# Five norms: three squares go straight to TensorE, the mean is squared before it is copied, and weight splits move behind the last sums of a projection

## The chip, the cores and the metric

The kernel runs on the 8 cores of one Trainium2 chip. Each core has five engines that run their own instruction streams and meet at semaphores: TensorE (PE, matmuls; PEld is its loading of weights), VectorE (DVE), ScalarE (ACT), GpSimd (POOL) and SyncE (SP), which issues the DMA transfers of the weights. The metric is device microseconds of the slowest core. The cores exchange nothing: each computes its own 128 tokens, and for the causal parts the 32 tokens in front of them, from its own copy of the weights.

## What is computed

A trunk of two layers over 1024 tokens and a width of 1024. Every one of its four sub-layers ends in the same way, and the convolution module has a norm of its own inside:

```python
def layer_norm(x, g, b, eps=1e-5):
    mu = jnp.mean(xf, axis=-1, keepdims=True)
    var = jnp.mean(jnp.square(xf - mu), axis=-1, keepdims=True)
    y = (xf - mu) * lax.rsqrt(var + eps)
    return y * g + b

# layer 0: y = hybrid_mixer(x)   (gated MLP and sparse attention, then the projection w_out)
# layer 1: y = conv_module(x)    (conv_in, gate, depthwise conv of 31 taps, layer_norm, silu, conv_out)
x = layer_norm(ALPHA * x + y, ...)
f = (silu(x @ w_gate) * (x @ w_up)) @ w_down          # 1024 -> 2816 -> 1024
x = layer_norm(ALPHA * x + f, ...)
```

That makes five norms in the program, numbered e = 0 to 4: after w_out (0), after the first FFN's down0 (1), inside the convolution module (2), after conv_out (3), and after down1 (4), which is the last work of the kernel.

## The kernel before

Channels lie on the 128 partitions, so a vector of 1024 channels is 8 tiles (KT = 8) of 128 partitions by the core's tokens: 160 (128 and the 32 in front) up to the convolution, 128 from there on. Weights are fp32 in memory. Each piece of 128 by 1024 is loaded into one of nine raw buffers (w_raw, late_raw), ScalarE rounds it to fp32r (w_hi, L389), VectorE subtracts this from the raw piece and keeps the rest as bf16 (w_lo, L398; this is called a split below), and a projection is a matmul with w_hi on both parts of the activations (L629) and one with w_lo (L636). SyncE loads the next piece into a raw buffer as soon as the split has freed it (L449).

The order of splits is written out ahead: linear_ahead[s] says how many pieces must be rounded and split when the sums of step s are made, and upto(n, engine) works off the stream up to there. So a split stands in VectorE's stream between the sums of two output tiles.

The function outputs(name) closes a projection. For each of its 8 output tiles m, VectorE first works off its splits, then adds the two halves of the product to the residual (L1483 and L1488, with a bias L1485; this last one signals sum_done), prepares the next tile of the residual (L1494), and from m = 3 on adds the square of tile m - 2 to sq_sum (square_sum, L1430). ScalarE squares each tile (L1142). All values are shifted by the first tile's mean to keep the sums small.

The norm's statistics are made by TensorE: matmuls with a matrix of 1/1024 (mean_w) sum over the partitions and give the result to all of them. norm_share (L780) adds tile k to the mean in bank 6; norm_squares adds, in bank 7, sq_sum (L789), which holds the squares of tiles 0 to 5, then the square of tile 6 (L791), then, behind the last share of the mean, the square of tile 7 (L794). Then ScalarE copies the mean (L1147) and squares it (L1148), VectorE subtracts it from the sum of squares (the variance, L1456), ScalarE takes the root (L1150), VectorE the reciprocal (L1460). VectorE centers the tiles (L1440) and scales them (L1445), ScalarE applies gain and bias (L1161 to fp32r, L1162 in fp32), VectorE forms the rest of the split of the activations (L1451). While the chain runs, TensorE does groups of 8 matmuls on an identity that serve only to keep it busy (stay_busy, L505).

The second FFN's first products start at once for six tiles (AT_ONCE); their w_hi and w_lo pieces 1 to 6 must be ready in turn. For each pair of tiles VectorE sums gate and up (L1565), multiplies (L1573), and splits two further pieces.

## Time and profile before

| | |
|---|---|
| median of 3 runs | 586.47 us (584.74, 586.47, 599.45) |
| the profiled execution's own time | 585.28 us |
| its span, slowest core (core 3) | 582.5 us |
| spans of the eight cores | 579.7 to 582.5 us |
| busy: PE, DVE, ACT, POOL | 523.5, 446.2, 370.6, 59.8 us |
| mean granted clock, core by core | 0.96 to 0.979 |

The span goes from the first to the last instruction of a core. A busy share is an average over stages with different limits, so it does not say what a change in one stage is worth. The chain of waits is followed back from the last instruction to whatever released it. In a timeline each row is a start, a duration, the engine, the line, the operation with its output and inputs, and in brackets how long the engine had stood idle and who released it. Instructions of one engine overlap a little: the step from start to start is shorter than the duration. An fp32 matmul appears as two instructions.

### The profile page before, as it was taken

The numbers are of one execution on the slowest core, as the hardware profiler recorded it, in microseconds if no ns is written. First come the engines' busy times: TensorE is split into PE (matmuls) and PEld (weight loads), VectorE is DVE, ScalarE is ACT, GpSimd is POOL, SyncE is SP. The second block draws the span as 40 slices with busy tenths as digits, with TensorE's granted clock in tenths as the row PEclk, the third lists the DMA queues.
The fourth block names the chain that finished last, engine by engine and source line by source line (L and its number), as shares of the span: only waits on it lengthen the run. The fifth ranks groups of instructions, "written<-read, shape, count | busy, mean of one in ns | idle before, by whom it ended". The sixth has DMA issues, their size and how long they took to land.

```text
span 582.5 us, 11679 instructions; the slowest of 8 cores (579.7 to 582.5 us)
## 1 busy us (share of the span) xinstructions
PE 523.5 (90%) x4436; PEld 459.9 (79%) x4436; DVE 446.2 (77%) x902; ACT 370.6 (64%) x699; POOL 59.8 (10%) x120
## 2 busy tenths in 40 slices
PE   5999999969888997999998997899798699997994
PEld 3657897746566686999998997898788699997993
DVE  2654403586887588899996997799986889999695
ACT  3453414578667656798885857624437589898773
POOL 5100000231000170200005001002001010000000
PEclk8799999999998998999999998999899799999898
DMA  8880466788121086599998794352441639999961
GB/s 236 227 280 1 146 128 132 163 143 232 38 55 55 1 250 221 160 299 339 330 301 249 230 321 160 109 167 88 145 145 38 181 113 311 338 343 308 324 183 36
DMA packets 39843, 109.61 MB, mean 188 GB/s; under 512 B 3667, under 2 KB 14803, under 8 KB 39619
## 3 DMA queue, kind: packets, MB, share of 16 engines
q1 hardware_dynamic: 39040, 106.41, 60.1%
q0 software_dynamic: 640, 2.09, 1.4%
q8 instruction: 35, 0.57, 0.4%
q10 hardware_dynamic: 108, 0.38, 0.2%
q14 instruction: 20, 0.16, 0.1%
HBM read 108.26 MB, written 0.60 MB: 187 GB/s over the span
## 4 chain that ended last, share of the span: by engine, by line
PE 55%; DVE 25%; issue 9%; ACT 7%; DMA 3%; SPq 0%; POOL 0%; DVEq 0%; ACTq 0%
PE ps L629 19%; PE ps L636 9%; DVE w_lo L398 8%; PE ps L537 5%; PE ps L563 4%; PE ps L827 3%; PE ps L742 3%; ACT w_hi L389 3%; PE ps L545 2%; PE ps L728 2%; PE ps L569 2%; DMA w_raw<-in_x_t 2%; DMA w_raw<-in_weights 1%; DVE late_lo L398 1%; PE ps L587 1%
## 5 line engine op out<-in xcount | busy, mean ns | idle before, releaser
L398 DVE TENSOR_TENSOR w_lo<-w_raw,w_hi 128x1024 bf16<-128x1024 f32 x81 | 98.5, 1233 | 18.8 <-ACT w_hi L389 18.4
L389 ACT CAST w_hi<-w_raw 128x1024 fp32r<-128x1024 f32 (+1 forms) x85 | 86.4, 1035 | 13.4 <-DMA w_raw<-in_weights 8.6
L398 DVE TENSOR_TENSOR w_lo<-late_raw,w_hi 128x1024 bf16<-128x1024 f32 x75 | 90.9, 1222 | 4.8 <-ACT w_hi L389 4.6
L629 PE MATMUL ps<-act_r,w_hi 128*128 128x320 f32 (+1 forms) x480 | 86.7, 321 | 3.1 <-DVE q_f L1291 2.0
L389 ACT CAST w_hi<-late_raw 128x1024 fp32r<-128x1024 f32 x75 | 77.3, 1041 | 4.4 <-PE ps L636 4.4
L629 PEld LDWEIGHTS ps<-act_r,w_hi 128*128 128x128 f32 (+1 forms) x480 | 72.2, 190 | 4.2 <-DVE q_f L1291 2.4
L629 PE MATMUL ps<-act_r_m,w_hi 128*128 128x256 f32 x352 | 53.8, 294 | 2.0 <-DVE act_r_m L1451 2.0
L629 PE MATMUL ps<-h_r,w_hi 128*128 128x320 f32 (+1 forms) x304 | 48.1, 310 | 5.1 <-ACT w_hi L389 4.4
L629 PEld LDWEIGHTS ps<-h_r,w_hi 128*128 128x128 f32 x304 | 43.8, 199 | 6.4 <-ACT w_hi L389 5.4
L629 PEld LDWEIGHTS ps<-act_r_m,w_hi 128*128 128x128 f32 x352 | 46.6, 193 | 2.5 <-issue 2.3
L636 PE MATMUL ps<-act_b,w_lo 128*128 128x160 bf16 (+1 forms) x480 | 42.4, 234 | 2.7 <-DVE w_lo L398 2.7
L1664 POOL TENSOR_SCALAR_AFFINE_SELECT diag<-cols 128x512 f32<-128x512 f32 (+1 forms) x36 | 27.1, 791 | 163.8 <-PE ps L636 70.7
L636 PEld LDWEIGHTS ps<-act_b,w_lo 128*128 128x128 bf16 (+1 forms) x480 | 32.0, 98 | 8.4 <-DVE w_lo L398 3.2
L827 PE MATMUL ps<-conv_x,diag 128*128 128x128 f32 x274 | 34.9, 290 | 4.2 <-issue 4.2
L537 PE MATMUL ps<-x_r,w_hi 128*128 128x512 f32 (+1 forms) x128 | 33.7, 418 | 5.3 <-DVE x_r L395 3.1
L827 PEld LDWEIGHTS ps<-conv_x,diag 128*128 128x128 f32 x274 | 33.9, 205 | 4.6 <-issue 4.5
L537 PEld LDWEIGHTS ps<-x_r,w_hi 128*128 128x128 f32 x128 | 25.0, 205 | 15.1 <-DVE x_r L395 6.9
L742 PE MATMUL ps<-probs_t,v_sel_win 128*64 128x128 f32 x256 | 24.1, 295 | 5.8 <-ACT probs_t L1082 3.1
L505 PE MATMUL ps<-ident_b 128*128 128x128 bf16 x272 | 23.0, 247 | 5.6 <-DVE rstd L1456 2.7
L1142 ACT ACTIVATE square<-res 128x160 f32<-128x160 f32 (+1 forms) x32 | 10.3, 323 | 27.3 <-DVE res L1488 20.5
L636 PE MATMUL ps<-act_b_m,w_lo 128*128 128x128 bf16 x352 | 26.4, 221 | 0.0
L505 PEld LDWEIGHTS ps<-ident_b 128*128 128x128 bf16 x272 | 20.2, 113 | 7.7 <-DVE rstd L1456 3.7
(244 smaller groups left out, 1021.0 us busy)
## 6 DMA issues: line engine op xcount, KB each, us to landing
w_raw<-in_weights SPq DMA_DIRECT2D x94, 512.0 KB, 6.3
late_raw<-in_weights SPq DMA_DIRECT2D x88, 512.0 KB, 6.6
w_raw<-in_x_t SPq DMA_DIRECT2D x8, 512.0 KB, 5.9
nbias<-bias_scratch SPq DMA_DIRECT2D x6, 512.0 KB, 13.1
w<-in_w SPq DMA_DIRECT2D x1, 1024.0 KB, 10.1
nbias_late<-bias_scratch SPq DMA_DIRECT2D x2, 512.0 KB, 18.4
nbias<-bias_scratch SPq DMA_DIRECT2D x8, 112.0 KB, 9.3
res<-in_x_own POOLq DMA_DIRECT2D x1, 640.0 KB, 8.6
```

The lines of the kernel that those rows point to most:

```text
L389: nc.scalar.copy(out, raw).then_inc(hi_done, 1)
L398: e.tensor_tensor(lo_part(c, 0, c.cols), raw, hi_part(c, 0, c.cols), ALU.subtract).then_inc(c.lo[0], 1)
L505: nc.tensor.matmul(ps[:, b, 0:P], ident_b[:], ident_b[:], start=True, stop=True)
L537: nc.tensor.matmul(ps[:, banks[h], 0:n], hi_part(c, k * P, (k + 1) * P), x_r[:, x, k, t0 + h * n:t0 + (h + 1) * n], start=(k == 0 and x == ...
L545: last = nc.tensor.matmul(ps[:, banks[h], 0:n], lo_part(c, k * P, (k + 1) * P), x_b[:, k, t0 + h * n:t0 + (h + 1) * n], start=False, stop= ...
L563: nc.tensor.matmul(out, x_r[:, x, k, t * P:(t + 1) * P], hi_part(c, *cut), start=(k == 0 and x == 0), stop=False)
L569: last = nc.tensor.matmul(out, x_b[:, k, t * P:(t + 1) * P], lo_part(c, *cut), start=False, stop=(k == KT - 1))
L629: nc.tensor.matmul(ps[0:m, b, 0:2 * t], hi_part(c, o_, o_ + m), x(k)[0], start=(k == 0), stop=False)
L636: last = nc.tensor.matmul(ps[0:m, b, 0:t], lo_part(c, o_, o_ + m), x(k)[1], start=False, stop=(k == tiles - 1))
L742: last = nc.tensor.matmul(ps[at % 2 * DH:(at % 2 + 1) * DH, b, 0:P], v, probs_t[0:w, gi % 3, j * P:(j + 1) * P], start=(at < 2), stop=(at ...
L827: last = nc.tensor.matmul(taps_sum(c), diag[c][:, j, :], conv_x[:, c, CONV_W - 1 - j:CONV_W - 1 - j + TM], start=(j == 0), stop=(j == PE_T ...
L1664: last = nc.gpsimd.affine_select(out=diag[c][:, at:at + n, :], in_=cols[:, t0:t0 + n].unsqueeze(2).broadcast_to([P, n, P]), compare_op=ALU ...
```

## The change

TensorE now takes the squares of tiles 5, 6 and 7 directly, and sq_sum holds tiles 0 to 4; so VectorE makes one addition less in each norm. ScalarE squares the mean first, into rstd, and copies it afterwards. VectorE forms the variance first and then centers three tiles; the order of centering behind the reciprocal is shifted by one. In outputs(name), held bounds the splits that are made between the sums: for w_out and conv_out no split is made in front of the last two sums, for down0 one split less in front of the last one. At most one of the splits held back is made between the last sum and the norm; conv_out's second is left to the place behind the norm.

```diff
--- before.py
+++ after.py
@@ -785,10 +785,11 @@
 
             t = NORM_T[e]
             bank(7, (ln_var, e + 1))
-            pe.wait_ge(ln_sqsum, (KT - 3) * (e + 1))
+            pe.wait_ge(ln_sqsum, (KT - 4) * (e + 1))
             nc.tensor.matmul(ps[:, 7, 0:t], mean_w[:], sq_sum[:, 0:t], start=True, stop=False)
-            pe.wait_ge(ln_sq, KT * e + KT - 1)
-            nc.tensor.matmul(ps[:, 7, 0:t], mean_w[:], square[:, KT - 2, 0:t], start=False, stop=False)
+            for k in (KT - 3, KT - 2):
+                pe.wait_ge(ln_sq, KT * e + k + 1)
+                nc.tensor.matmul(ps[:, 7, 0:t], mean_w[:], square[:, k, 0:t], start=False, stop=False)
             norm_share(e, KT - 1)
             pe.wait_ge(ln_sq, KT * (e + 1))
             nc.tensor.matmul(ps[:, 7, 0:t], mean_w[:], square[:, KT - 1, 0:t], start=False, stop=True).then_inc(ln_sums, 1)
@@ -1144,8 +1145,8 @@
         def norm(e):
             t = NORM_T[e]
             act.wait_ge(ln_sums, 2 * e + 1)
+            nc.scalar.activation(rstd[:, 0:t], ps[:, 6, 0:t], ACT.Square).then_inc(ln_mean, 1)
             nc.scalar.copy(mean[:, 0:t], ps[:, 6, 0:t]).then_inc(ln_mean, 1)
-            nc.scalar.activation(rstd[:, 0:t], ps[:, 6, 0:t], ACT.Square).then_inc(ln_mean, 1)
             act.wait_ge(ln_var, e + 1)
             nc.scalar.activation(rstd[:, 0:t], rstd[:, 0:t], ACT.Sqrt, bias=eps[:]).then_inc(ln_sd, 1)
             if e < 4:
@@ -1426,7 +1427,7 @@
             t = NORM_T[e]
             dve.wait_ge(ln_sq, KT * e + k + 1)
             if k > 1:
-                dve.wait_ge(ln_sqsum, (KT - 3) * e + k - 1)
+                dve.wait_ge(ln_sqsum, (KT - 4) * e + k - 1)
             nc.vector.tensor_tensor(sq_sum[:, 0:t], square[:, 0, 0:t] if k == 1 else sq_sum[:, 0:t], square[:, k, 0:t],
                                     ALU.add).then_inc(ln_sqsum, 1)
 
@@ -1449,12 +1450,10 @@
                 dve.wait_ge(ln_hi, KT * e + k + 1)
                 dve.wait_ge(ln_y, KT * e + k + 1)
                 nc.vector.tensor_tensor(act_hl(t)[:, k, 1, :], y, act_hl(t)[:, k, 0, :], ALU.subtract).then_inc(ln_lo, 1)
-            centered(0)
-
-            dve.wait_ge(ln_mean, 2 * e + 2)
             dve.wait_ge(ln_sums, 2 * e + 2)
             nc.vector.tensor_tensor(rstd[:, 0:t], ps[:, 7, 0:t], rstd[:, 0:t], ALU.subtract).then_inc(ln_var, 1)
-            for k in range(1, 4):
+            dve.wait_ge(ln_mean, 2 * e + 2)
+            for k in range(3):
                 centered(k)
             dve.wait_ge(ln_sd, e + 1)
             nc.vector.reciprocal(rstd[:, 0:t], rstd[:, 0:t]).then_inc(ln_rstd, 1)
@@ -1462,8 +1461,8 @@
             for k in range(KT + 2):
                 if k < KT:
                     scaled(k)
-                if k + 4 < KT:
-                    centered(k + 4)
+                if k + 3 < KT:
+                    centered(k + 3)
                 if k >= 2 and e < 4:
                     parts(k - 2)
             if e < 4:
@@ -1471,8 +1470,9 @@
 
         def outputs(name):
             t, e = tokens(name), NORM_OF[name]
+            held = linear_ahead[STEP[name, KT - 3]] if name.endswith("_out") else linear_ahead[STEP[name, KT - 1]] - (name == "down0")
             for m in range(KT):
-                upto(linear_ahead[STEP[name, m]], dve)
+                upto(min(linear_ahead[STEP[name, m]], held), dve)
                 s, x = STEP[name, m], res[:, m, 0:t]
                 other, got = ps[:, lin_bank[name, m], t:2 * t], ps[:, lin_bank[name, m], 0:t]
                 dve.wait_ge(lin_full, s + 1)
@@ -1493,8 +1493,9 @@
                     x = res[:, m + 1, 0:t]
                     nc.vector.scalar_tensor_tensor(out=x, in0=x, scalar=ALPHA, in1=shift[:, 0:t],
                                                    op0=ALU.mult, op1=ALU.subtract).then_inc(ln_pre, 1)
-                if m >= 3:
+                if 3 <= m < KT - 1:
                     square_sum(e, m - 2)
+            upto(min(linear_ahead[STEP[name, KT - 1]], held + 1), dve)
             norm(e)
 
         def convolution(c, *between):
@@ -1546,7 +1547,7 @@
 
                     convolution(c, *[lambda: glu(c + 1)] * (c + 1 < KT), *[lambda: sums(c + 2)] * (c + 2 < KT))
                     upto(conv_ahead(c, 4), dve)
-                    if c >= 3:
+                    if 3 <= c < KT - 1:
                         square_sum(2, c - 2)
                 norm(2)
                 outputs("conv_out")
```

VectorE at w_out's last three sums, and the start of the norm. Before:

```order
L1430 TENSOR_TENSOR sq_sum<-sq_sum,square 128x160
L398 TENSOR_TENSOR w_lo<-late_raw,w_hi 128x1024
L1483 TENSOR_TENSOR res<-res,ps 128x160
L1488 TENSOR_TENSOR res<-res,ps 128x160
L1494 SCALAR_TENSOR_TENSOR res<-res,shift 128x160
L1430 TENSOR_TENSOR sq_sum<-sq_sum,square 128x160
L1483 TENSOR_TENSOR res<-res,ps 128x160
L1488 TENSOR_TENSOR res<-res,ps 128x160
L1430 TENSOR_TENSOR sq_sum<-sq_sum,square 128x160
L1440 TENSOR_TENSOR res<-res,mean 128x160
L1456 TENSOR_TENSOR rstd<-ps,rstd 128x160
```

After:

```order
L1431 TENSOR_TENSOR sq_sum<-sq_sum,square 128x160
L1483 TENSOR_TENSOR res<-res,ps 128x160
L1488 TENSOR_TENSOR res<-res,ps 128x160
L1494 SCALAR_TENSOR_TENSOR res<-res,shift 128x160
L1431 TENSOR_TENSOR sq_sum<-sq_sum,square 128x160
L1483 TENSOR_TENSOR res<-res,ps 128x160
L1488 TENSOR_TENSOR res<-res,ps 128x160
L398 TENSOR_TENSOR w_lo<-late_raw,w_hi 128x1024
L1454 TENSOR_TENSOR rstd<-ps,rstd 128x160
```

Of the splits (L398) the one in front of tile 6 has gone behind tile 7's sum, one addition to sq_sum and one centering (L1440) ahead of the variance are gone.

VectorE at the second FFN's start, from the last rests of the activations (act_r_m) to the first two pairs. Before:

```order
L1451 TENSOR_TENSOR act_r_m<-res,act_r_m 128x128 x3
L398 TENSOR_TENSOR w_lo<-late_raw,w_hi 128x1024
L398 TENSOR_TENSOR w_lo<-w_raw,w_hi 128x1024 x2
L1565 TENSOR_TENSOR sum_f<-ps,half 128x2x128
L1573 TENSOR_TENSOR h_f<-sum_f,silu_f 128x128
```

After:

```order
L1452 TENSOR_TENSOR act_r_m<-res,act_r_m 128x128 x3
L398 TENSOR_TENSOR w_lo<-late_raw,w_hi 128x1024 x2
L398 TENSOR_TENSOR w_lo<-w_raw,w_hi 128x1024 x2
L1566 TENSOR_TENSOR sum_f<-ps,half 128x2x128
L1574 TENSOR_TENSOR h_f<-sum_f,silu_f 128x128
```

One split that stood in front of conv_out's last sum now stands in front of the FFN's first pair sum (L1565, now L1566).

TensorE at w_out's norm. Before:

```order
L780 MATMUL ps<-res,mean_w 128x160 x2
L789 MATMUL ps<-sq_sum,mean_w 128x160
L791 MATMUL ps<-square,mean_w 128x160
L780 MATMUL ps<-res,mean_w 128x160
L794 MATMUL ps<-square,mean_w 128x160
L505 MATMUL ps<-ident_b 128x128 x32
```

After:

```order
L780 MATMUL ps<-res,mean_w 128x160 x2
L789 MATMUL ps<-sq_sum,mean_w 128x160
L792 MATMUL ps<-square,mean_w 128x160 x2
L780 MATMUL ps<-res,mean_w 128x160
L795 MATMUL ps<-square,mean_w 128x160
L505 MATMUL ps<-ident_b 128x128 x32
```

The squares taken directly ahead of the last share (L780) are two instead of one.

## Rows read from the trace of the kernel before

**Rows 1.** The page: the chain that ended last, by engine.

```profile
PE 55%; DVE 25%; issue 9%; ACT 7%; DMA 3%; SPq 0%; POOL 0%; DVEq 0%; ACTq 0%
```

**Rows 2.** Timeline, last norm: start us, us, engine, line, operation, out<-in, count, [idle before <-releaser].

```profile
571.94 0.66 PE L780 MATMUL ps<-res,mean_w 128*128 128x128 f32 x4
...
572.46 0.29 DVE L1488 TENSOR_TENSOR res<-res,ps 128x128 f32<-128x128 f32 x1
572.66 0.28 DVE L1430 TENSOR_TENSOR sq_sum<-sq_sum,square 128x128 f32<-128x128 f32 x1
...
573.10 0.46 PE L789 MATMUL ps<-sq_sum,mean_w 128*128 128x128 f32 x2 [0.50 <-DVE sq_sum L1430]
...
573.62 0.39 PE L780 MATMUL ps<-res,mean_w 128*128 128x128 f32 x2
...
573.84 0.39 PE L794 MATMUL ps<-square,mean_w 128*128 128x128 f32 x2
574.04 0.27 ACT L1147 COPY mean<-ps 128x128 f32<-128x128 f32 x1 [0.95 <-PE ps L780]
...
574.54 0.28 DVE L1456 TENSOR_TENSOR rstd<-ps,rstd 128x128 f32<-128x128 f32 x1
```

**Rows 3.** Timeline, tail of w_out and its norm.

```profile
221.14 1.22 DVE L398 TENSOR_TENSOR w_lo<-late_raw,w_hi 128x1024 bf16<-128x1024 f32 x1
222.28 0.32 DVE L1483 TENSOR_TENSOR res<-res,ps 128x160 f32<-128x160 f32 x1
...
223.69 0.32 DVE L1488 TENSOR_TENSOR res<-res,ps 128x160 f32<-128x160 f32 x1
...
226.04 0.32 DVE L1456 TENSOR_TENSOR rstd<-ps,rstd 128x160 f32<-128x160 f32 x1
```

**Rows 4.** Timeline, the convolution's norm, TensorE.

```profile
430.79 1.95 PE L505 MATMUL ps<-ident_b 128*128 128x128 bf16 x32
...
432.74 0.46 PE L789 MATMUL ps<-sq_sum,mean_w 128*128 128x128 f32 x2
```

**Rows 5.** Timeline, tail of conv_out and its norm.

```profile
457.15 0.81 PE L636 MATMUL ps<-act_b_m,w_lo 128*128 128x128 bf16 x8
...
459.94 0.35 DVE L1485 SCALAR_TENSOR_TENSOR res<-ps,cols,res 128x128 f32<-128x128 f32 x1
...
461.34 0.63 PE L780 MATMUL ps<-res,mean_w 128*128 128x128 f32 x2
...
461.76 0.63 PE L794 MATMUL ps<-square,mean_w 128*128 128x128 f32 x2
...
462.51 0.28 DVE L1456 TENSOR_TENSOR rstd<-ps,rstd 128x128 f32<-128x128 f32 x1
```

**Rows 6.** Timeline, VectorE at the second FFN's start.

```profile
475.12 0.41 DVE L1565 TENSOR_TENSOR sum_f<-ps,half 128x256 f32<-128x256 f32 x1
...
476.85 1.23 DVE L398 TENSOR_TENSOR w_lo<-w_raw,w_hi 128x1024 bf16<-128x1024 f32 x1 [0.64 <-ACT w_hi L389]
```

**Rows 7.** Window 476.85 to 533.00: PE, PEld, DVE, ACT, POOL busy, clock, DMA, GB/s.

```profile
476.85:533.00 56.15, 56.15 (x601) 53.00 (x598) 56.15 (x84) 50.62 (x94) 0.00 (x0) 1.00 0.98 323
```

**Rows 8.** DMA issues, 476 to 572 us: operation, count, KB each, median us to landing.

```profile
late_raw<-in_weights SPq DMA_DIRECT2D x28, 512.0 KB, 7.3
```

**Rows 9.** TensorE behind down0's norm, core 3.

```profile
358.00 0.95 PE L629 MATMUL ps<-act_r,w_hi 128*128 128x320 f32 x4 [1.10 <-DVE act_r L1451]
...
366.66 2.39 PE L636 MATMUL ps<-act_b,w_lo 128*128 128x160 bf16 x32
```

**Rows 10.** The same, core 0.

```profile
357.63 0.82 PE L629 MATMUL ps<-act_r,w_hi 128*128 128x320 f32 x4 [1.10 <-DVE act_r L1451]
...
364.74 2.39 PE L636 MATMUL ps<-act_b,w_lo 128*128 128x160 bf16 x32
```

**Rows 11.** Window 358 to 362: us, TensorE busy, granted clock, DMA share, GB/s; core 3.

```profile
358.00:362.00 4.00, 4.00 (x17) 0.57 0.01 2
```

**Rows 12.** The same window, core 0.

```profile
358.00:362.00 4.00, 4.00 (x30) 1.00 0.00 0
```

## The prediction

> **What bounds the kernel now.** I read the page's chain of waits first: of the 582.5 us of the span, TensorE holds 55% in it, VectorE 25% and ScalarE 7% [rows 1]. So this is a kernel of stages: TensorE runs the long projections, and between them stands a norm in which the engines take turns. The change touches only the five norms and the few VectorE instructions ahead of them, so the timeline of each norm's turn matters, not the shares of the whole.
>
> The last norm shows the turn undisturbed [rows 2]. The last sum of the residual starts at 572.46 and ends at 572.75. Then VectorE adds one more square to sq_sum (572.66 to 572.94), and only then, at 573.10, TensorE starts the sum of squares. The share of the mean that was ready at 572.75 stands behind it and one more square, and starts at 573.62. ScalarE copies the mean at 574.04 (0.27 us), then squares it, and VectorE forms the variance at 574.54. Nothing else runs: from 572.75 to 574.54, 1.8 us pass in series.
>
> In front of w_out's norm VectorE is the late one: it starts a weight split at 221.14, the sum behind it at 222.28 without any wait in brackets, and the variance at 226.04 [rows 3]. So one split holds VectorE for 1.14 us, start to start. conv_out's tail is the same with a split ahead of each of its last sums [rows 5].
>
> **The change, part by part.**
>
> *Squares on TensorE, mean squared first.* sq_sum is complete one tile earlier, so TensorE can take it and two squares before the last sum arrives. In the last norm one matmul of this size follows the other in 0.22 us (573.62 to 573.84; each is two instructions in the trace). Two shares run ahead of sq_sum from 571.94. Five steps, for these two, sq_sum and two squares, bring the last share to 573.1; by its data it could start at 572.75 plus the 0.16 us that lay between sq_sum's end and 573.10, so at 572.9. I take 573.1, 0.5 us earlier than now. The square of the mean then starts in the place of the copy, at 573.5, ends at 573.8 if it takes what the copy takes, and the variance follows at 573.85: 0.7 us earlier than 574.54. The later copy is hidden behind the variance. After the reciprocal five instead of four tiles are centered between the scalings; in four norms ScalarE paces these with two activations for each tile, in the last one each of VectorE's pairs matches one of ScalarE's, and I set off 0.05 us there. The added matmul is 0.22 us of TensorE and lies in front of the last sum, where TensorE waits anyway; without that cover it costs its 0.22 us. That gives 0.65 us for the last norm, 0.7 for down0's.
>
> *The convolution's norm.* There 32 matmuls that keep TensorE busy run from 430.79 to 432.74, and sq_sum's matmul starts in that same instant [rows 4]. TensorE is therefore late by itself, the added matmul stands ahead of the share, and its 0.22 us eats most of what squaring first gives. I take 0.05; the ends are 0.7 and a loss of 0.2.
>
> *w_out's tail.* One split leaves the place ahead of the last but one sum: both last sums come 1.14 us earlier. It now stands between the last sum and the variance. The sum's row of before starts 2.35 us ahead of the variance, at 223.69, and moves to 222.55; the split occupies VectorE from 222.8 to 223.9, and the variance could start at 226.04 - 1.14 - 0.7 = 224.2, so it is covered by 0.3 us; without the cover it costs the difference. Gain 1.14 + 0.7 = 1.84. down0's split moves the same way, from a place where VectorE waited for TensorE anyway: 0 there, and covered behind.
>
> *conv_out's tail.* Two splits leave. Sum 7 could come 2.28 us earlier, but it needs TensorE's last product, which ends at 457.15 + 0.81 = 457.96; so the last sum moves from 459.94 to about 458.35, by 1.6. Here TensorE ran at its lower clock, 0.42 us for a step (461.34 to 461.76) instead of 0.22, so the shares, sq_sum and two squares fill TensorE until 459.9, and the last share moves from 461.34 by 1.45 us only. The variance moves with it: 1.45.
>
> *One of those two splits is only put off.* It now runs after the norm, in front of the FFN. There VectorE issues its first pair sum at 475.12 and, after 0.64 us of waiting for ScalarE, the split at 476.85 [rows 6]; that wait hangs on the pair sum through silu and the next cast, so a split more ahead of the sum moves all of it by 1.14. From 476.85 to 533.00 VectorE is busy 56.15 us of 56.15 [rows 7]: this half of the FFN has no room to take it back. Loss 1.14. The ends are 0 (if the wait absorbed it) and 1.14 plus one transfer: a load that used to be issued before the norm now comes after it, when transfers of 512 KB take 7.3 us to land and queue on one another [rows 8]. At 323 GB/s one more is 1.6 us. ScalarE waited for no landing in this stretch, so I take 0 for it.
>
> *Clock.* At the first products behind down0's norm, core 3 goes through the fp32r phase in 366.66 - 358.00 = 8.66 us, core 0 in 364.74 - 357.63 = 7.11 [rows 9, 10]: from 358 to 362 the first had a granted clock of 0.57, most of it at the 1.2 GHz level, the second 1.00, the 2.4 GHz level [rows 11, 12]. TensorE had stood nearly still for the norm in both. That is 1.55 us by luck, and the change shifts when such a stretch falls. I set 0 and keep plus and minus 1.55 as bounds. The Trainium skill, "TensorE: Matmul & The Clock Gate", section "Why this matters for your kernels", would have idle gaps between bursts of matmuls kept short, since an idle engine falls to the lower clock. By that rule alone the 0.7 us less of standing still would bring core 3 to core 0's time; core 0, with the same gap, shows that this case does not hang on the gap alone.
>
> **Sum.** 1.84 (w_out) + 0.7 (down0) + 0.05 (convolution) + 1.45 (conv_out) - 1.14 (split put off) + 0.65 (last norm) = 3.55 us, 0.6%. The cores do not wait for one another, and each has this chain. Against the profiled execution's own 585.28 us this gives 581.7. That execution lies 1.2 us under the median of the three shown, 586.47, so by that median it would be 582.9. I take 582.2, between.
>
> **Rivals.**
> *A: the gain is given back by the put-off work.* The split costs 1.14, the late load 1.6 more, because transfers are already back to back, and TensorE's step in the convolution's norm 0.2. For it: VectorE has no idle time there. Against: no cast waited for a landing. Left: 3.55 - 1.6 - 0.25 = 1.7 us, so about 583.6 on the profiled execution's scale. 20%.
> *B: more than the sum.* The earlier norms keep TensorE's clock up behind down0 (1.55) and in conv_out's tail, where at full clock the last share would follow the sum and 2.28 + 0.7 instead of 1.45 would be won (1.5 more). For it: core 0. Against: where a core is as core 0, there is nothing to win behind down0, and the slowest core counts. 3.55 + 3.05 = 6.6 us: 578.7. The rule named above points this way, with an amount that only these rows give. 20%.
> *C: slower than before.* The low clock of w_out's norm now falls in an idle stretch, and moves onto the first products of the next stage, as it already does behind down0. Three stages (the FFN's two beginnings and the convolution's) at 1.55 us each are 4.65, with the late load 6.25; the sum turns to 2.7 us slower, 588.0. It decides for slower when two of the three stretches and the load come together, that is 3.1 + 1.6 against 3.55. For it: core 3 shows the price. Against: it has to fall badly three times on the slowest core. 10%.
> *D: the gain is there in the trace and gone in the time,* since the slowest core is another one with another place of its low clock: within 1 us of before. 10%.
>
> **How the numbers follow.** The forecast has 40%, and its own range is 581.0 to 583.5. Executions before lie from 584.7 to 586.5 apart from one at 599.45, so 1 us either way has to be added on both sides of the cases: B's lower end gives 577.7, D and half of C the upper, 587.0. The predicted time is 582.2, the range 577.7 to 587.0. With 2% (11.7 us) as about what a measurement of this kernel can tell from no change, no case reaches it in either direction: within 2% 0.95, faster by over 2% 0.02, slower by over 2% 0.03.
>
> **What would show it.** In the new trace: sq_sum's matmul starts before the last sum in four norms, and the variance about 1.1 us after the last sum's end instead of 1.8. In w_out's tail no split between the last three sums, and the split behind them ends before the variance starts. In the convolution's norm nothing is won. At the second FFN's start four splits in a row, the pair sum 1.1 us later against the end of conv_out's norm, and a wait of TensorE there. It would be wrong if ScalarE began to wait for landings in the second FFN, if the variance waited for the moved split, or if the granted clock behind w_out's norm fell to half.

## The result

The changed kernel takes 580.76 us in the median of 4 runs (580.55 to 581.64). The kernel before took 584.74 and 586.47 us beside it; an execution in which the cores of one or both halves of the chip show a lower granted clock and the time is some per cent longer (599.45 and 615.08 us here) is left out of this ratio and of every ratio and comparison below. The ratio is 0.9911, with a 95% interval from 0.9894 to 0.9928: about 0.9% faster, 5.2 us of 585.6. The forecast was 582.2 us, 1.4 us too slow.

The page of the changed kernel, slowest core (core 2); the last line is the chain that ended last, as in [rows 1]:

```profile
span 578.6 us, 11686 instructions; the slowest of 8 cores (575.8 to 578.6 us)
...
PE 523.1 (90%) x4443; PEld 460.2 (80%) x4446; DVE 446.7 (77%) x897; ACT 370.4 (64%) x699; POOL 59.5 (10%) x120
...
PE 56%; DVE 24%; issue 9%; ACT 8%; DMA 3%; SPq 0%; POOL 0%; ACTq 0%; DVEq 0%
```

Busy times are the old ones within 0.5 us, and the chain too: no engine's total shrank by more than that, and the gain lies in shorter turns between engines. So the profile is read stage by stage, at the starts of marked instructions on VectorE, on all eight cores. These are means over the cores, so that they add up. A sum's start is the start of its last addition (L1488), but conv_out's first sum is taken from its first operation on:

| from start to start | before | after | won | forecast |
|---|---|---|---|---|
| kernel's start to w_out's last sum | 223.72 | 222.27 | 1.45 | 1.14 |
| last sum to w_out's variance | 2.51 | 1.58 | 0.93 | 0.70 |
| variance to first FFN's first pair sum | 13.32 | 14.28 | -0.96 | 0 |
| to down0's last sum | 111.99 | 111.99 | 0 | 0 |
| last sum to down0's variance | 2.36 | 1.66 | 0.70 | 0.70 |
| variance to the convolution's variance | 79.53 | 78.74 | 0.79 | 0.05 |
| to conv_out's first sum | 10.50 | 10.52 | -0.02 | 0 |
| conv_out's first to its last sum | 15.26 | 13.57 | 1.69 | with the next: |
| last sum to conv_out's variance | 2.41 | 1.77 | 0.64 | 1.45 |
| variance to second FFN's first pair sum | 12.61 | 13.76 | -1.15 | -1.14 |
| to down1's last sum | 97.44 | 97.51 | -0.07 | 0 |
| last sum to last variance | 2.08 | 1.38 | 0.70 | 0.65 |
| variance to the end | 7.90 | 7.92 | -0.02 | (in the 0.65) |
| whole span | 581.64 | 576.96 | 4.68 | 3.55 |

The last norm of the changed kernel, to be laid beside [rows 2] (start, duration, engine, line, operation, count, idle before and its releaser):

```profile
569.29 0.39 PE L789 MATMUL ps<-sq_sum,mean_w 128*128 128x128 f32 x2
569.32 0.29 DVE L1488 TENSOR_TENSOR res<-res,ps 128x128 f32<-128x128 f32 x1
...
569.52 0.61 PE L792 MATMUL ps<-square,mean_w 128*128 128x128 f32 x4
...
569.97 0.39 PE L780 MATMUL ps<-res,mean_w 128*128 128x128 f32 x2
...
570.39 0.28 ACT L1148 ACTIVATE rstd<-ps 128x128 f32<-128x128 f32 x1 [0.44 <-PE ps L780]
570.56 0.26 ACT L1149 COPY mean<-ps 128x128 f32<-128x128 f32 x1
570.70 0.29 DVE L1454 TENSOR_TENSOR rstd<-ps,rstd 128x128 f32<-128x128 f32 x1 [1.09 <-ACT rstd L1148]
```

sq_sum's matmul now starts 0.03 us ahead of the last sum, not 0.64 us behind its start. The last share starts at 569.97, 0.65 us behind the last sum's start, where it was 1.16; ScalarE squares first; and the variance stands at 1.38 us instead of 2.08.

w_out's tail, to be laid beside [rows 3]:

```profile
222.38 0.32 DVE L1483 TENSOR_TENSOR res<-res,ps 128x160 f32<-128x160 f32 x1
...
222.73 0.32 DVE L1488 TENSOR_TENSOR res<-res,ps 128x160 f32<-128x160 f32 x1
...
222.97 1.22 DVE L398 TENSOR_TENSOR w_lo<-late_raw,w_hi 128x1024 bf16<-128x1024 f32 x1
...
223.98 0.30 ACT L1148 ACTIVATE rstd<-ps 128x160 f32<-128x160 f32 x1 [0.55 <-PE ps L780]
...
224.32 0.33 DVE L1454 TENSOR_TENSOR rstd<-ps,rstd 128x160 f32<-128x160 f32 x1
```

The split behind the last sum ends at 224.19. The variance needed ScalarE's square, which ended at 224.28. So the split is covered, by 0.1 us and not by the 0.3 that I had worked out.

conv_out's tail, to be laid beside [rows 5], and VectorE at the second FFN's start, beside [rows 6]:

```profile
454.57 1.08 PE L636 MATMUL ps<-act_b_m,w_lo 128*128 128x128 bf16 x8
...
456.01 0.35 DVE L1485 SCALAR_TENSOR_TENSOR res<-ps,cols,res 128x128 f32<-128x128 f32 x1
...
456.28 1.21 DVE L398 TENSOR_TENSOR w_lo<-late_raw,w_hi 128x1024 bf16<-128x1024 f32 x1
...
457.66 0.39 PE L780 MATMUL ps<-res,mean_w 128*128 128x128 f32 x2
```

```profile
467.61 2.35 DVE L398 TENSOR_TENSOR w_lo<-late_raw,w_hi 128x1024 bf16<-128x1024 f32 x2
469.88 2.35 DVE L398 TENSOR_TENSOR w_lo<-w_raw,w_hi 128x1024 bf16<-128x1024 f32 x2
472.15 0.41 DVE L1566 TENSOR_TENSOR sum_f<-ps,half 128x256 f32<-128x256 f32 x1
...
473.87 1.22 DVE L398 TENSOR_TENSOR w_lo<-w_raw,w_hi 128x1024 bf16<-128x1024 f32 x1 [0.65 <-ACT w_hi L389]
```

On this core TensorE was at its lower clock in conv_out's tail. Its two shares, sq_sum and two squares fill it from 455.44 on, and the last share (457.66) starts 1.65 us behind the last sum's start; the variance follows 2.38 us behind it (458.39). On five of the eight cores it follows after 1.40. At the FFN's start four splits stand in a row (two rows of two), and the wait of 0.65 us for ScalarE is still there behind the pair sum: the split was not absorbed. TensorE, which had no idle time around the pair sum before, now waits for it, as forecast:

```profile
472.61 1.21 PE L629 MATMUL ps<-act_r_m,w_hi 128*128 128x256 f32 x8 [0.84 <-DVE sum_f L1566]
```

The forecast had the clock at nothing. These are windows of TensorE: busy time, granted clock, DMA share, GB/s. The first of each pair runs from 2 us ahead of w_out's variance to 2.2 behind it, the second covers the first FFN's first products, 4.2 to 8.2 us behind the variance. Before, core 3:

```profile
224.04:228.24 4.20, 3.21 (x25) 0.66 0.90 328
230.24:234.24 4.00, 3.89 (x26) 1.00 0.00 0
```

After, core 2, and then core 3:

```profile
222.32:226.52 4.20, 2.97 (x29) 1.00 1.04 365
228.52:232.52 4.00, 3.89 (x16) 0.57 0.06 24
```

```profile
221.71:225.91 4.20, 2.98 (x29) 1.00 0.84 281
227.91:231.91 4.00, 3.89 (x27) 1.00 0.00 0
```

Before, seven of the eight cores had the lower clock inside the norm, where TensorE only waits and fills, and all eight were back at full clock, 2.4 GHz, for the first products. After, all eight go through the norm at full clock, and five fall mostly to the 1.2 GHz level at the first products. Those five take 14.85 us from variance to pair sum, the other three 13.3. Core 3 of the changed kernel did the same 17 and 16 matmuls in the norm as core 2 (in the 2.2 us behind the variance and the 2 us after these) and kept its clock.

### The profile page after: what moved, and what is told of

The parts are those of the page before. It is cut to its first block, busy times and chain, and to the rows that moved or that the text cites. A ratio compares the mean times of both kernels' runs of the same rounds, so it can differ in the third digit from the quotient of the medians.

```text
span 578.6 us, 11686 instructions; the slowest of 8 cores (575.8 to 578.6 us)
## 1 busy us (share of the span) xinstructions
PE 523.1 (90%) x4443; PEld 460.2 (80%) x4446; DVE 446.7 (77%) x897; ACT 370.4 (64%) x699; POOL 59.5 (10%) x120
## 4 chain that ended last, share of the span: by engine, by line
PE 56%; DVE 24%; issue 9%; ACT 8%; DMA 3%; SPq 0%; POOL 0%; ACTq 0%; DVEq 0%
PE ps L629 20%; PE ps L636 9%; DVE w_lo L398 8%; PE ps L537 5%; PE ps L563 4%; PE ps L828 3%; PE ps L742 3%; ACT w_hi L389 3%; PE ps L545 2%; PE ps L728 2%; PE ps L569 2%; PE ps L780 2%; DMA w_raw<-in_x_t 1%; DMA w_raw<-in_weights 1%; PE ps L587 1%
## 5 line engine op out<-in xcount | busy, mean ns | idle before, releaser
L398 DVE TENSOR_TENSOR w_lo<-w_raw,w_hi 128x1024 bf16<-128x1024 f32 x81 | 98.5, 1233 | 18.4 <-ACT w_hi L389 18.0
L398 DVE TENSOR_TENSOR w_lo<-late_raw,w_hi 128x1024 bf16<-128x1024 f32 x75 | 90.8, 1221 | 4.8 <-ACT w_hi L389 4.6
L505 PE MATMUL ps<-ident_b 128*128 128x128 bf16 x272 | 21.7, 236 | 7.3 <-DVE rstd L1454 2.3
L505 PEld LDWEIGHTS ps<-ident_b 128*128 128x128 bf16 x272 | 18.6, 107 | 9.5 <-DVE rstd L1454 3.0
```

Of the source, the lines that this page charges most:

```text
L398: e.tensor_tensor(lo_part(c, 0, c.cols), raw, hi_part(c, 0, c.cols), ALU.subtract).then_inc(c.lo[0], 1)
L505: nc.tensor.matmul(ps[:, b, 0:P], ident_b[:], ident_b[:], start=True, stop=True)
```

## The experiments

Each group below had the kernel before on its chip. Beside e1 to e4 that took 586.66 us, beside e5 to e8 586.24, beside e12 to e14 586.10. Beside e9 to e11 it took 603.79 us and gives no measure, so those three are compared with each other alone. "Cores low" are those that take 14.8 us or more from w_out's variance to the first pair sum.

**The parts alone.** e1 has the norms' edits without held; e2 has held on the old norms; e3 has only the three squares (ScalarE copies first, VectorE centers first); e4 only the order.

```diff
# e1: the splits as before
-            held = linear_ahead[STEP[name, KT - 3]] if name.endswith("_out") else ...
-                upto(min(linear_ahead[STEP[name, m]], held), dve)
+                upto(linear_ahead[STEP[name, m]], dve)
-            upto(min(linear_ahead[STEP[name, KT - 1]], held + 1), dve)
```

> Only the norm part of the change: three squares straight to TensorE, the mean squared first, the variance ahead of the centering. The weight splits stay where they were. Theory P (the parts add up, each in its own place): from the last sum to the variance 1.4 to 1.7 us instead of 2.4 in every output norm, about 0.3 us in the convolution's norm, nothing lost at the second FFN's start (12.6 us from conv_out's variance to the first pair sum, as before), about 3 us in all. Rival Q (the norm part only pays because the splits have left VectorE): from the last sum to the variance less than 0.4 us is won in w_out and conv_out. Rival R (the clock decides): the steps change as P says, but FFN 0's start takes 1.5 us more on several cores, and the total is under 2 us.

> Only the move of the weight splits (held); squares, order of the mean and of the variance as before. Theory P: w_out's last sum 1.14 us earlier, conv_out's sums 1.6 to 2.2 us earlier, 1.14 us lost between conv_out's variance and the second FFN's first pair sum (13.75 instead of 12.6), from the last sum to the variance unchanged at 2.36, total about 2 us. Rival Q: the split behind the last sum delays the variance, so that the last sum to the variance grows by some tenths. Rival S (the put-off split is absorbed by VectorE's wait for ScalarE): 12.6 us, as before.

> The norm part without its order: TensorE takes three squares and VectorE adds one less, but ScalarE still copies the mean first and VectorE centers one tile ahead of the variance. Theory P: of the 0.70 us that an output norm gains from the last sum to the variance, 0.5 come from here (the last share is no longer behind sq_sum and a square), in the convolution's norm nothing or a loss of 0.1 to 0.2, because TensorE is late there by its own 32 matmuls. Rival T: the order gives the most and this gives 0.2.

> The order alone: ScalarE squares the mean first, VectorE forms the variance first and then centers three tiles; squares as before. Theory P: 0.2 us for each norm, the convolution's too, 1 us in all, about what 3 rounds can just tell. Rival T: 0.5 for each. Rival U: the variance is bound by the last square's matmul, not by the mean, and the order gives nothing.

| | median us | ratio, 95% | last sum to variance: w_out, down0, conv_out, down1 | conv_out's sums | cores low |
|---|---|---|---|---|---|
| e1 norms | 582.77 | 0.9937 [0.9917, 0.9957] | 1.58, 1.66, 1.34, 1.38 | 15.25 | 0 |
| e2 splits | 583.27 | 0.9937 [0.9912, 0.9962] | 2.36, 2.36, 2.15, 2.08 | 12.99 | 0 |
| e3 squares | 583.03 | 0.9935 [0.9909, 0.9960] | 1.81, 1.88, 1.59, 1.58 | 15.25 | 0 |
| e4 order | 586.23 | 1.0000 [0.9982, 1.0019] | 2.54, 2.13, 2.65, 1.89 | 15.25 | 0 |

(Medians over the cores.) In the last norm the three squares are worth 2.08 - 1.58 = 0.50 us and the order 2.08 - 1.89 = 0.19; together 0.69, of the 0.70 of the changed kernel. They add, and down0 says the same (0.48 and 0.23 of 0.70). e4 as a whole comes to nothing in the time, where 1 us had been expected. Five of its cores take 80.3 us from down0's variance to the convolution's, as three did in the kernel before, and behind w_out only two of its cores show the 0.23 us that the order gives (2.13); the other six, at the lower clock there, take 2.47 to 2.83. In e2 conv_out's sums win 2.27 us, a little more than the 1.6 to 2.2 expected.

In e1 to e4 and in the kernel before no core is low at the first FFN, in the changed kernel five are: it takes both parts together. e1 and e2 win 3.9 and 3.4 us by their medians; the changed kernel's 5.2 are 2.1 less than their sum. The five low cores' 1.53 us would be most of that, but the intervals of the three ratios together are as wide as the difference, so this account is argued and not shown.

**Is it the standing still?** e5 fills more of the norm: 16 instead of 8 matmuls on the identity behind the root, 18 behind the first scaled tile. e13 fills less: 1 instead of 8 behind root, reciprocal and first scaled tile. e14 is the changed kernel as the measure of e12 and e13.

```diff
# e5
-                for step in ((ln_var, e + 1), (ln_sd, e + 1), (ln_rstd, e + 1), (ln_t, KT * e + 1)):
+                for step, n in (((ln_var, e + 1), BUSY), ((ln_sd, e + 1), 2 * BUSY), ((ln_rstd, e + 1), BUSY),
+                                ((ln_t, KT * e + 1), 2 * BUSY + 2)):
-                    stay_busy(7, BUSY)
+                    stay_busy(7, n)
# e13
-                    stay_busy(7, BUSY)
+                    stay_busy(7, BUSY if step[0] is ln_var else 1)
```

> The changed kernel with more of the matmuls that only keep TensorE busy: behind the root 16 instead of 8, behind the first scaled tile 18 instead of 8, in the four norms that have them; they fit into the time in which TensorE stood still. In the changed kernel five of eight cores lose 1.53 us at the first FFN's start by a low granted clock, in the kernel before three cores lost it behind down0. Theory G (the standing still of TensorE ahead of the first products decides): from w_out's variance to the first pair sum 13.3 us on all eight cores, no core with a low clock behind down0, about 1.5 us less for the slowest core. Theory L (where a core stands in time when its norm comes decides, the filling does not reach it): still 14.85 on some cores, total as the changed kernel's. Rival H: the added matmuls are in the way and the first product starts later.

> The changed kernel with one filling product instead of 8 behind the root, the reciprocal and the first scaled tile of each norm; behind the variance the 8 stay. Theory (how long TensorE stands still ahead of the first products of the next stage sets on how many cores the clock falls there): 14.8 us from w_out's variance to the first FFN's first pair sum on all eight cores (five of eight in the changed kernel, none of eight with more filling), over the convolution's norm 80.3 us on all eight, variance of the third norm to the first pair sum 13.8 to 15.3 us, median 1.5 to 4 us over the changed kernel beside it. Rival (the five cores are a matter of the moment and not of the filling): three to five of eight cores at 14.8 us, and a median within 1 us of the changed kernel.

> The changed kernel unaltered, on the chip of the two others of this call, as their measure. 580.8 us median, between 580.3 and 581.6; 14.85 us from w_out's variance to the first FFN's first pair sum on two to five cores, 13.3 us on the others; variance of the third norm to the first pair sum 13.75 us on those that keep the clock.

Measured: e5 580.39 us, ratio 0.9900 [0.9866, 0.9934]; e13 586.32 us, 1.0018 [0.9999, 1.0037]; e14 580.81 us, 0.9922 [0.9904, 0.9939]. Cores low: none in e5, 6 in e14, all eight in e13, where the step takes 14.85 to 15.86 us. Over the convolution's norm e13's cores need 80.2 to 81.2 us, e14's 78.7 to 78.8 on seven of eight. e13's 5.5 us over e14 are more than the 1.5 to 4 expected; from the convolution's variance to conv_out's first sum its cores also take 1.0 to 1.25 us longer, which the expectation does not name. The same two windows in e13, core 2:

```profile
221.37:225.57 4.20, 2.58 (x22) 1.00 0.82 275
227.57:231.57 4.00, 3.80 (x15) 0.58 0.00 0
```

TensorE's idle times ahead of the first product (in brackets) are 1.01 and 1.67 us in e13, core 0, where the changed kernel has 0.62 and 1.10:

```profile
227.91 0.59 PE L505 MATMUL ps<-ident_b 128*128 128x128 bf16 x2 [1.01 <-DVE rstd L1459]
230.17 0.61 PE L629 MATMUL ps<-act_r,late_hi 128*128 128x320 f32 x1 [1.67 <-DVE act_r L1452]
```

```profile
226.98 1.07 PE L505 MATMUL ps<-ident_b 128*128 128x128 bf16 x16 [0.62 <-DVE rstd L1459]
229.15 0.38 PE L629 MATMUL ps<-act_r,late_hi 128*128 128x320 f32 x1 [1.10 <-DVE act_r L1452]
```

So within the changed kernel the filling sets how many cores fall: 0 of 8 with more, then 5, 3 and 6 of 8 in three profiles as it is, and 8 of 8 with less. e6, e7, e8, e10 and e11 below have the same code up to there and show 1, 3, 2, 3 and 4. That the moment alone decides has fallen. The changed kernel lies at the edge, where some cores fall and some do not. Whether it is the number of matmuls or the length of the idle times that counts is not separated, since e5 and e13 alter both. Nor is the filling all of it: the kernel before and e1 to e4 have the changed kernel's groups of 8 and no low core among 40 at the first FFN, and behind down0's norm, with the same idle times of 0.62 and 1.10 us, three cores of the kernel before fell and none of the changed kernel. The 21 filling matmuls a norm that e13 leaves out are worth 5.5 us here (586.32 against 580.81), as much as the whole change. But e5's extra filling did not shorten the time measurably: its second FFN took 98.0 us or more on six cores, where the changed kernel has three of those.

**conv_out alone.** e6 keeps conv_out's splits as they were, e7 gives the put-off split to GpSimd while the norm begins, e8 gives four of the FFN's splits (up1, tiles 5, 9, 13 and 17) to GpSimd.

```diff
# e6
-            held = linear_ahead[STEP[name, KT - 3]] if name.endswith("_out") else ...
+            held = linear_ahead[STEP[name, KT - 3]] if name == "w_out" else ...
# e7
-            on_pool = weights < 2 or item in (("gates", 0), ("u", 2))
+            on_pool = weights < 2 or item in (("gates", 0), ("u", 2), ("up1", 1))
...
         norm_casts(2)
+        upto(after(("up1", 1)), pool)
         norm_casts(3)
```

> The changed kernel, but conv_out keeps its splits between the last sums as before; w_out and down0 as changed. Theory P: conv_out's sums take 15.25 us from the first to the last as before instead of 13.0 to 14.0, and from the variance to the first pair sum 12.6 instead of 13.75, so 0.5 to 1.1 us are lost against the changed kernel on a core at full clock. Rival V (the put-off split costs all that its place gives): as fast as the changed kernel within 0.3 us.

> The changed kernel, with the split that was put off behind conv_out's norm (up1, tile 1) given to GpSimd, which makes it ahead of its casts in that norm (2.36 us for one in the kernel before). Theory P: 12.6 instead of 13.75 us from conv_out's variance to the first pair sum, 1.1 us less in all. Rival W (GpSimd and VectorE get in each other's way, or the casts come late): VectorE's splits and sums around it take longer, and less than 0.5 us is left.

> The changed kernel, with 4 of the second FFN's 44 gate and up splits given to GpSimd. Theory B (VectorE bounds the gate and up half of the second FFN, busy 56.15 of 56.15 us): 1 to 1.5 us less from the first pair sum to down1's last sum, less than 4 x 1.14 because TensorE's own step of 2.93 us a pair is close under VectorE's 3.01. Rival X (TensorE or the transfers bound it, VectorE only looks full): no change. Rival W: GpSimd's 2.4 us split slows VectorE beside it, and the FFN takes longer.

e6: 581.46 us, ratio 0.9926 [0.9906, 0.9946]; conv_out's sums 15.26 us, last sum to variance 1.34, variance to pair sum 12.62, together 29.2. The changed kernel needs 28.1 to 28.8 at full clock or part of it and 30.1 on its three slowest cores. So conv_out's part is worth 0.4 to 1.1 us on five cores, net of the put-off split, and costs 0.9 on the three that keep the lower clock through the tail; all eight cores of e6 had full clock there. In the mean over the cores the three stages take 29.1 us in the changed kernel and 29.2 in e6, and the times of the runs don't tell them apart.

e7: 583.31 us, ratio 0.9948 [0.9922, 0.9975]. The put-off split is gone from the FFN's start (12.61 us instead of 13.75), and a full 1.0 us appears at the norm, 2.42 us from last sum to variance. Core 0:

```profile
452.44 2.36 POOL L398 TENSOR_TENSOR w_lo<-late_raw,w_hi 128x1024 bf16<-128x1024 f32 x1 [14.51 <-ACT w_hi L389]
452.97 0.29 DVE L1483 TENSOR_TENSOR res<-res,ps 128x128 f32<-128x128 f32 x1 [0.52 <-PE ps L636]
...
453.56 2.32 DVE L398 TENSOR_TENSOR w_lo<-late_raw,w_hi 128x1024 bf16<-128x1024 f32 x1
...
455.80 0.28 DVE L1454 TENSOR_TENSOR rstd<-ps,rstd 128x128 f32<-128x128 f32 x1
```

GpSimd's split ends at 454.80. VectorE's began at 453.56 and took 2.32 us instead of 1.22: it ends 1.08 us behind GpSimd's, as if it had hardly moved until then. The sum at 452.97, which reads one input from PSUM, was not slowed. The Trainium skill, "SBUF — State Buffer", section "SBUF: two separate sides", tells of such a lock: an operation of VectorE with two inputs in SBUF and one of GpSimd that reads SBUF share a pair of ports, and the one that comes second is held up until the first ends. These rows agree with it.

e8: 583.54 us, 0.9966 [0.9946, 0.9985]. 1 to 1.5 us less had been expected of the second FFN, if VectorE bounds it; it takes 99.64 us instead of 97.3 in the median over the cores (97.0 at best). Core 1:

```profile
488.05 2.44 POOL L398 TENSOR_TENSOR w_lo<-late_raw,w_hi 128x1024 bf16<-128x1024 f32 x1 [10.24 <-ACT w_hi L389]
...
489.22 2.35 DVE L398 TENSOR_TENSOR w_lo<-late_raw,w_hi 128x1024 bf16<-128x1024 f32 x1 [0.45 <-ACT w_hi L389]
...
490.54 0.62 PE L636 MATMUL ps<-act_b_m,w_lo 128*128 128x128 bf16 x8 [0.79 <-POOL w_lo L398]
```

VectorE's split is stretched by as much again (489.22 to 491.57, 1.08 us behind GpSimd's end), and TensorE waits 0.79 us for GpSimd's.

**A split let through inside the norm.** e10 makes the put-off split inside conv_out's norm behind the last scaled tile (k = 7, counted from 0) and the rest of tile 5, where VectorE waits for ScalarE anyway; e11 makes one there and one two tiles earlier (k = 5); e9 is the changed kernel beside them. The edit of e10:

```diff
                 if k >= 2 and e < 4:
                     parts(k - 2)
+                if e == 3 and k == 7:
+                    upto(linear_ahead[STEP["conv_out", KT - 1]], dve)
```

> The changed kernel once more, beside the next two on one chip: about 0.99 of the kernel before, and the steps of its trace as they were (1.58, 1.66, 1.40 us from the last sum to the variance, 13.75 to the second FFN's first pair sum); the low clock at the first FFN's start on some cores again if it is luck of time.

> The changed kernel with the put-off split made by VectorE inside conv_out's norm, behind the rest of tile 5, where VectorE waits for ScalarE's activations. Theory P (the put-off split costs its 1.14 us because it stands in front of the first pair sum, and the norm's second half is paced by ScalarE): the first pair sum 12.6 to 12.8 us behind the variance instead of 13.75, the last sum of down1 about 1 us earlier. Rival Y (TensorE's products wait for the rests of tiles 6 and 7, which now come up to 0.7 us later): 13.3 or more, nothing left.

> As the last one, with one more split taken from behind the norm to behind the rest of tile 3: two splits inside the norm. Theory P with VectorE as the bound of the second FFN's first half: another 0.3 to 1.1 us less in front of the first pair sum. Rival Y: the rests of tiles 4 to 7 come later than ScalarE's pace, TensorE waits, and it is slower than with one.

e9 581.51 us, e10 580.85, e11 581.68. Variance to pair sum: 13.75, 12.79 and 12.97 us; second FFN: 97.0 at best, 97.36 and 98.35 in the median. So the first split is hidden for 0.96 of its 1.14 us ahead of the pair sum. On cores with the shortest second FFN 0.36 us of it come back there (97.33 in e10, 96.97 in e9), which leaves 0.6. The second split costs more than it hides. By the medians over the cores the span is 1.6 us shorter in e10 than in e9 (575.70 against 577.35), but more than half a microsecond of that lies ahead of w_out's last sum, where the code is the same. The runs' medians, each of the slowest core, differ by 0.7 and overlap.

**Both together.** e12 is e10 with e5's filling. (Its split stands where e10's does, behind the scaled tile with k = 7, the eighth and last.)

> Two edits on the changed kernel: one of the four put-off splits is let through on VectorE behind the seventh scaled tile of the third norm (as in the run with one split in the norm), and 8, 16, 8 and 18 filling products stand behind the variance, the root, the reciprocal and the first scaled tile instead of 8 each (as in the run with more filling). Theory (the two add): variance of the third norm to the first pair sum of the second FFN 12.8 us, conv_out's sums 13.0 to 14.0 us, all eight cores 13.3 us from w_out's variance to the first FFN's first pair sum, 78.65 us over the convolution's norm on all eight, second FFN 97.0 to 97.4 us on cores that keep the clock; median of the runs 579.3 us, about 1.2 us under the changed kernel beside it. Rival (what the filling saves comes back as a low clock later, as in the run with more filling, whose second FFN took 98.0 us on six cores): second FFN 98.0 us on most cores and a median within 0.5 us of the changed kernel.

e12: 578.38 us (577.93 to 578.50), ratio to before 0.9876 [0.9859, 0.9894]. The changed kernel beside it took 580.81 (580.29 to 582.27): 2.4 us, 0.4%, and no run of the one overlaps a run of the other. That the two edits win together is shown by this; neither is resolved alone. Cores low: none; variance to pair sum 12.79; second FFN 97.3 to 97.4 on all eight cores. What e5 lost in the second FFN does not appear here. TensorE around w_out's variance and at the first products, core 2:

```profile
219.10:223.30 4.20, 3.42 (x37) 1.00 0.76 213
225.30:229.30 4.00, 3.88 (x27) 1.00 0.02 4
```

e12 beats both kernels. It came out 0.9 us below the 579.3 expected; I have not shown why the second FFN keeps its clock in it.

## Why the prediction was right or wrong

The norm's chain and the put-off split came as forecast. Two steps failed: the clock, set at 0 as luck, and the step from the sum to "no change that can be told". Three terms were mis-sized besides: in the means over the cores w_out by 0.54 us, the convolution's stage by 0.74 and conv_out's tail by 0.88, together 2.16 us too little, against which the first FFN's low clock took 0.96. With small differences of -0.1 us in the rest that leaves the 1.1 us by which the sum of 3.55 was short of the 4.68 measured: the total came close because the misses partly cancelled.

**Chain of the norm: right, to 0.05 us.** 0.70 was forecast for down0 and 0.65 for the last norm; 0.70 and 0.68 came, and e3 and e4 show the two halves (0.5 and 0.2) where I had put them. sq_sum's matmul was to start before the last sum in four norms. It starts 0.12 us before the sum's start behind w_out and 0.02 before in the last norm, 0.03 after it behind down0, and behind conv_out from 0.08 before to 0.39 after; nothing hangs on the sign, since the last share follows in its place.

**w_out's tail: right in kind, undersized.** 1.84 forecast, 2.38 measured. e2 alone makes the last sum earlier by about the 1.14 us forecast (223.72 to 222.57). Of the 0.54 too little, 0.31 lie ahead of the last sum; among the kernels with the same splits up to there the mean of that sum's start goes from 221.65 (e14) to 223.36 (e11), so no cause can be read from 0.31. The other 0.23 lie behind it: in the kernel before, the lower clock fell into this norm on seven cores and stretched it on four of them to between 2.56 and 2.70 us, and I took 2.35 from a core where it did not.

**The put-off split: right.** -1.14 forecast, -1.15 measured, and nothing of it came back, with a wait of TensorE of 0.84 us for the pair sum: ScalarE waited for no landing from 468 to 526 us, so the late load cost nothing, and rival A fell.

**conv_out's tail: the term was mis-sized.** I had 1.45 us, because I let TensorE's lower clock hold the last share back as in the one core that I read. Measured 2.33 in the mean. Against a core of the kernel before at full clock in its norm it is 3.0 on two cores at full clock throughout (12.98 and 1.40 us against 15.26 and 2.14), 2.4 to 2.6 with the lower clock only ahead of the last sum, and 1.0 to 1.8 where it lasts through the shares, as on three cores of eight; the 1.45 fits those alone. The term should have been given per clock, with its own mean.

**The convolution's norm: mis-sized.** I had 0.05 and the statement that nothing is won there. From sq_sum's matmul to the variance nothing is: 1.45 us before and 1.46 after on every core, as the added matmul and squaring first cancel. But that matmul itself starts 0.28 us earlier behind down0's variance, on six of the eight cores, which makes 0.27 (78.94 to 78.67). I had read core 3 alone, where the filling matmuls end at 432.74, and took TensorE for late by itself. But VectorE's last addition ends there at 432.58, and sq_sum's matmul starts 0.16 us behind it, as in the last norm. On core 0 of the kernel before the filling ends at 430.69, and the matmul starts 0.15 us behind the addition, which the change takes away:

```profile
428.80 1.89 PE L505 MATMUL ps<-ident_b 128*128 128x128 bf16 x31
...
430.38 0.28 DVE L1430 TENSOR_TENSOR sq_sum<-sq_sum,square 128x128 f32<-128x128 f32 x1
...
430.81 0.46 PE L789 MATMUL ps<-sq_sum,mean_w 128*128 128x128 f32 x2
```

Two cores of the changed kernel win nothing (78.95 and 78.97). On one of them, core 3, sq_sum's matmul starts 0.30 us behind the start of the last square, directly behind the filling matmuls, where core 0 has 0.04: there TensorE is late by itself. The rest of the 0.79 is clock: three cores at 80.5 before, none after.

**Clock at 0: this step failed.** Its two bounds of 1.55 us were right in size: 1.5 us were lost at the first FFN on five cores, and 1.55 won back over the convolution's stage, where three cores of the kernel before were low and none of the changed kernel in this profile. In the means that is -0.96 and +0.58, so they cancel in part. The second need not be the change's doing: e9 and e14, the same kernel, have two cores and one at 80.2 to 80.3 us there. The first is: no core of 40 is low at the first FFN in the kernel before and e1 to e4, and 27 of 64 are in the eight profiles with the changed code up to there. One of the signs that the prediction itself named for being wrong came with it: the granted clock behind w_out's norm at 0.57. What failed was calling it luck and giving it 0. e13 and e5 show that the filling in the norm moves it from all cores to none.

The prediction also reads that TensorE "had stood nearly still for the norm" behind down0. It had not: from 351.30 to 357.50 TensorE was busy for 3.67 us on core 3 and 3.44 on core 0, of 6.20, both at full clock, and its idle times from the variance to the first product were the same on both, 0.80, 0.62 and 1.10 us. So there was no single long standstill that 0.7 us less could have ended. The rule of the Trainium skill, "TensorE: Matmul & The Clock Gate", section "Why this matters for your kernels", is about single idle gaps, longer than any in these norms (1.8 us at most, in e13). By it nothing would have fallen here; the traces show 0.57 on five cores of the changed kernel behind gaps of at most 1.11 us, and the measurement decides.

**Rivals.** B (full clock in conv_out's tail and behind down0) happened in both places on part of the cores, C (the low clock moves out of w_out's norm onto the next stage's first products) happened at one of its three stages, on five cores. I had them as alternatives with the forecast between; they can occur at once on different cores and stages, and did. D fell: the gain in the spans (4.7 us) is there in the time (5.2).

**Same against faster: this step failed too.** The prediction took 2% (11.7 us) as about what a measurement can tell from no change and gave 0.95 to a time within it. The time did stay within 2%, but the interval was 0.17% wide to each side, so the gain of 0.9% is clear. No row is given for the 2%. The cases themselves, with 80% of the chances, said faster by 0.3 to 1.3%.

## What to carry to other kernels

Give each term of the sum a value at either level of TensorE's clock and read it from several cores; a row from one core is one of them. When a serial stretch between two stages gets shorter or idler, look at whether the low clock stays in it, where it is free, or comes out at the next stage's first products; leaving out 21 of the matmuls that only keep TensorE busy in each norm cost 5.5 us here, and 18 more of them, joined with one split moved into VectorE's waiting time, brought the best version. When an operation with two SBUF inputs is handed from VectorE to GpSimd, look at what VectorE runs beside it: in e7 and e8 a neighbour took 1.1 us longer.

## What was not expected of the hardware

- A split on GpSimd (2.36 to 2.44 us) stretches a split of VectorE that starts during it from 1.22 to 2.32 and 2.35 us, both times to 1.08 us behind GpSimd's end.
- Two cores of one run with the same matmuls and the same gaps in the norm (17 and 16 matmuls, 0.62 and 1.10 us of idle time) differ in the granted clock behind it: 0.57 and 1.00. Why one of them falls stays open. So does why e2 has the same 17 and 16 matmuls and none of its cores falls, though its norm is 0.8 us longer ahead of the variance, and why it takes the norm's edits and the moved splits together for any core to fall.
